# Band matmuls of a pooling layer: overlapping token tiles, token sums inside the projection, last squares from the accumulators

## Chip, cores and metric

The kernel runs on one core of one Trainium2 chip. The metric is the device time of one execution in microseconds. Three runs of the kernel before gave 1645.07, 1645.82 and 1648.28 us.

## The reference

Two transformer blocks follow one another on 256 tokens of 1024 features; the second puts 16 meta tokens ahead, so that it works on 272. The change touches its first mixer, a causal pooling over the last 2, 4, 8 or 16 tokens, one window for each group of 256 features:

```
def causal_multiscale_pool(h, w, b, scale):
    ...
    for g, win in enumerate(POOL_WINDOWS):
        lo = jnp.maximum(t + 1 - win, 0)
        cnt = (t + 1 - lo).astype(jnp.float32)
        pooled.append((csg[:, 1:, g] - csg[:, lo, g]) / cnt[None, :, None])
    pooled = jnp.stack(pooled, axis=2)
    diff = (pooled - hg).astype(h.dtype)
    y = jnp.einsum('blgc,gcd->blgd', diff, w) + b
    return y.reshape(bsz, L, D) * scale
```

`h` is the RMS norm of the state, and the state gets the RMS norm of the result added. Feed-forward layers (SwiGLU) stand before and behind.

## The kernel before

The state lies transposed: `X` (`x_state`) has the features on the partitions, in 8 tiles of 128, and the tokens in the free dimension. Every weight chunk comes from HBM into `w_raw` (two buffers, loaded by SyncE), is split by ScalarE into a rounded high part (`split`, L1194) and by VectorE into the rest (`split`, L1682), and each product is three f32r matmuls (high by high, high by low, low by high). SyncE loads a chunk when the split of the chunk before the last is done. Each engine's program is written out by hand, and the engines wait on one another's semaphores, so the order of the text is the order of the work on each engine.

The pool layer stands between two feed-forward layers. Its own steps are these.

- The state is multiplied by the gain and split into `XH` and `XL` (`xg_high` on ScalarE, `xg_low` on VectorE); ScalarE squares the state, and VectorE folds the squares into `square_sum` (`fold_squares`, L1705).
- **The projection** (TensorE, L1011 to L1023) comes ahead of the pooling, since the two commute. For each of four groups `q` it has the tokens as the stationary operand, in the tiles `TOKENS` (L76): 0 to 127, 128 to 255, and the last 16. Each tile takes six matmuls with 256 columns; the 16-token tile goes to the bank `spare0`.
- **The token sums** (L1024 to L1027): three f32 matmuls of `square_sum` with a column of ones give each token's mean square as a column. `keep_busy` (L559) is a matmul of constants that nobody reads; it keeps TensorE at work. ScalarE takes logarithm and exponential (`tokens_root`), VectorE a Newton step (`tokens_rstd`), and the two scale the projected tokens into `Z` (`pool_mixed`), ScalarE the first and third tile, VectorE the second (L1548 to L1552, L2248 to L2251).
- **The band matmuls** (L1031 to L1042): for each group `j` and each half `m` of its features (128 at a time), `Z` is the stationary operand and a band matrix (`pool_band`, f32, loaded by DMA long before) the moving one. A token only changes columns at or behind its own, so the first tile is multiplied with columns 0 to 271, the second with 128 to 271, the third with 256 to 271, all accumulated in one bank.
- **Evacuation**: ScalarE scales and biases each group into `evac_a` (L1560) and squares that (L1570; the last group L1566 into `sqlast`, which raises `post_sq`). VectorE multiplies by the gain of the norm into `mixer_out` (L2259) and adds the squares to `square_sum`.
- **The closing norm**: TensorE does two keep-busy matmuls, then `sum_with_last` (L550): a column sum of `square_sum` (L553) and two of `sqlast` (L556), for which it waits on `post_sq`. ScalarE's logarithm (L1236) and VectorE's Newton step and residual (`post_norm`) follow, and then the next feed-forward layer.

Of the kernel before, what the change touches and what calls it, by code (L numbers as in the profile page):

```python
# [11 lines left out]
ACT = mybir.ActivationFunctionType  # L12
ALU = mybir.AluOpType
# [3 lines left out]
P = 128  # L17
D = 1024
KD = D // P
# [56 lines left out]
TOKENS = [(0, P), (P, P), (2 * P, META)]  # L76
BAND = sum(T2 - t0 for t0, _ in TOKENS)

# [24 lines left out]
def constants():  # L103
# [24 lines left out]
    for g, w in enumerate(WINDOWS):  # L128
        o = g * BAND
        for t0, nt in TOKENS:  # L130
            row = t0 + np.arange(nt)[:, None]
            mean = np.where((row <= col) & (row > col - w), 1.0 / np.minimum(col + 1, w), 0.0) - (row == col)
            band[0:nt, o:o + T2 - t0] = mean[:, t0:]
            o += T2 - t0
    return c, band
# [76 lines left out]
def two_blocks_kernel(nc, A, consts, window, out):  # L212
# [3 lines left out]
    with ctx:  # L216
# [48 lines left out]
        cosA, sinA, cosB, sinB = (place(n, [P, SEQ]) for n in ("cos_a", "sin_a", "cos_b", "sin_b"))  # L265
        lam = place("lambda_cols", [P, 8])
        rowsum = place("row_sums", [P, 4, 2])
        rowneg = place("row_neg_max", [P, 4, 2])
# [251 lines left out]
        def _(pe):  # L520
# [488 lines left out]
            for q in range(4):  # L1009
                pe.wait_ge(S["xg_ready"], n.add("xg_ready", 1 if q else 2))  # L1010
                for i, (t0, nt) in enumerate(TOKENS):  # L1011
                    c0 = q % 2 * 256
                    dst = acc[q // 2][:, i, c0:c0 + 256] if i < 2 else sp[0][0:META, q // 2, c0:c0 + 256]
                    for k in range(2 * q, 2 * q + 2):
                        hw, lw = cols(g.c0, k * 256, (k + 1) * 256)
                        t = slice(t0, t0 + nt)
                        pe.matmul(dst, XH[:, k, t], hw, start=k == 2 * q, stop=False)
                        pe.matmul(dst, XH[:, k, t], lw, start=False, stop=False)
                        ins = pe.matmul(dst, XL[:, k, t], hw, start=False, stop=k == 2 * q + 1)
                if q % 2:  # L1020
                    ins.then_inc(S["z_full"] if q == 1 else S["w_used"], 1)
                if q < 3:
                    keep_busy(normps, 1, 256)  # L1023
            pe.wait_ge(S["sq_read"], n.add("sq_read"))  # L1024
            for i in range(3):
                ins = pe.matmul(sp[1][:, 0, i:i + 1], sqsum[:, i * P:(i + 1) * P], ones[:, 0:1], start=True, stop=True)
            ins.then_inc(S["norm_sum"], 1)  # L1027
            keep_busy(sp[1][:, 1], 3)
            pe.wait_ge(S["window_in"], 32)
            for j, bank in enumerate((acc[0], sp[0], acc[1], acc[0])):  # L1030

                pe.wait_ge(S["z_act"], j // 2 + 1)
                pe.wait_ge(S["z_dve"], 1 if j == 0 else 2)
                if j == 3:
                    pe.wait_ge(S["act_evac"], g.r0 + 1)
                for m in range(2):
                    o, ch = j % 2 * BAND, j * 256 + m * P
                    for i, (t0, nt) in enumerate(TOKENS):
                        ins = pe.matmul(bank[:, m, t0:T2], Z[0:nt, i, ch:ch + P], band[j // 2][0:nt, o:o + T2 - t0],
                                        start=i == 0, stop=i == 2)  # L1040
                        o += T2 - t0
                ins.then_inc(S["pool_full"], 1)  # L1042
# [131 lines left out]
        def _(act):  # L1174
# [358 lines left out]
            for i in range(2):  # L1533
# [14 lines left out]
            act.activation(Z[:, 0, 0:512], acc[0][:, 0, :], ACT.Identity, scale=trstd[:, 0:1])  # L1548
            act.activation(Z[0:META, 2, 0:512], sp[0][0:META, 0, :], ACT.Identity, scale=trstd[0:META, 2:3])\
                .then_inc(S["z_act"], 1)  # L1550
            act.wait_ge(S["w_used"], g.c0 + 1)
            act.activation(Z[:, 0, 512:D], acc[1][:, 0, :], ACT.Identity, scale=trstd[:, 0:1]).then_inc(S["z_act"], 1)  # L1552
            for j, bank in enumerate((acc[0], sp[0], acc[1], acc[0])):
                act.wait_ge(S["pool_full"], j + 1)
                if j >= 2:
                    act.wait_ge(S["y_kept"], j - 1)
# [6 lines left out]
                ins.then_inc(S["act_evac"], 1)  # L1563
                act.wait_ge(S["act_evac"], g.r0 + j + 1)
                if j == 3:
                    act.activation(sqlast[:], ta[j % 2][:], ACT.Square, scale=D ** -0.5).then_inc(S["post_sq"], 1)  # L1566
                else:
                    par = n.add("squares") % 2
# [90 lines left out]
        def _(dve):  # L1659
# [402 lines left out]
            pb, ps_, sub_ = GAIN["pool_b_2"], GAIN["pool_scale_2"], GAIN["attn_subln_2"]  # L2062
            link(dve.tensor_tensor(gain[:, pb:pb + KD], gain[:, pb:pb + KD], gain[:, ps_:ps_ + KD], ALU.mult))
            link(dve.tensor_scalar(gain[:, sub_:sub_ + 1], gain[:, sub_:sub_ + 1], 1.0 - LAMBDA_INIT, None, ALU.mult))

# [164 lines left out]
            for q, (a, b) in enumerate(FINE):  # L2230
# [19 lines left out]
            dve.tensor_scalar(Z[:, 1, 512:D], acc[1][:, 1, :], trstd[:, 1:2], None, ALU.mult)  # L2250
            dve.tensor_scalar(Z[0:META, 2, 512:D], sp[0][0:META, 1, :], trstd[0:META, 2:3], None, ALU.mult)\  # L2251
                .then_inc(S["z_dve"], 1)
# [162 lines left out]
```

## Time and profile before

| | |
|---|---|
| median of three runs | 1645.82 us |
| span of the profiled execution, first to last instruction | 1639.2 us |
| median less that span | 6.6 us |
| TensorE matmul busy, weight load busy | 1596.5 us (97%), 1522.2 us (93%) |
| VectorE, ScalarE busy | 1011.4 us (62%), 763.7 us (47%) |
| mean granted TensorE clock | 0.997 of full speed |
| HBM read | 250.90 MB |

The page gives one profiled execution by its span; its device time is that span and the few microseconds around it. Matmuls are pipelined and their ends are modelled, so that a busy TensorE may still be waiting; starts are better to go by than ends. A chain follows the last instruction back to what released it, step by step, so time that is not on it was covered by something else.

### The profile page before, as it was taken

To read this page: it belongs to the slowest core of one execution; us is meant where nothing else is said; L and a number is where in the kernel's file an instruction comes from. 1 tells how busy PE (TensorE), PEld (TensorE's weight loads), DVE (VectorE), ACT (ScalarE), POOL (GpSimd) and SP (SyncE) were. 2 spreads that over 40 slices of the span, in tenths; PEclk is the share of its full clock that TensorE was granted. 3 is DMA by queue.
4 is the path that set the end of the run, shared out by engine and by line. 5 is a ranking of instruction groups with operands and counts; after the bars stand their busy time and mean duration, and the time that the engine had idled before them with its cause. 6 is when DMAs were issued, how large, how long until landed. Compare 5 with 4: busy or idle time off the path is not lost.

```text
span 1639.2 us, 31001 instructions
## 1 busy us (share of the span) xinstructions
PE 1596.5 (97%) x12665; PEld 1522.2 (93%) x12665; DVE 1011.4 (62%) x1239; ACT 763.7 (47%) x1004; POOL 22.7 (1%) x40
## 2 busy tenths in 40 slices
PE   7989999998999999999999999999999999999999
PEld 5969999998999998999978999989999898889998
DVE  7786665567666546565457665466664656676653
ACT  4345554447555435434445444344443435654443
POOL 0000000013000000000000000000000000000000
PEclk9999999999999999999999999999999999999999
DMA  6701566644266665556622556635567352246673
GB/s 165 184 27 56 180 200 182 196 142 122 78 180 197 188 185 167 176 163 198 183 77 87 174 178 200 182 103 180 179 188 194 102 184 78 78 129 190 194 212 96
DMA packets 347111, 253.03 MB, mean 154 GB/s; under 512 B 32622, under 2 KB 345868, under 8 KB 347036
## 3 DMA queue, kind: packets, MB, share of 16 engines
q1 hardware_dynamic: 345424, 250.00, 51.8%
q10 hardware_dynamic: 1612, 1.97, 0.4%
q8 instruction: 54, 0.88, 0.2%
q14 instruction: 21, 0.17, 0.0%
HBM read 250.90 MB, written 1.05 MB: 154 GB/s over the span
## 4 chain that ended last, share of the span: by engine, by line
PE 86%; DVE 8%; ACT 3%; DMA 2%; issue 1%; SPq 0%; ACTq 0%; DVEq 0%
PE acc L537 25%; PE acc L539 25%; PE acc L538 25%; DVE w_low L1682 2%; ACT w_high L1194 1%; PE acc L562 1%; PE spare L735 1%; PE acc L767 1%; DMA w_raw<-in_ffn_w_dram 1%; PE spare L562 1%; PE acc L753 1%; DVE x_state L1892 1%; DVE xg_low L1726 1%; DVE evac_a L1890 1%; PE acc L1089 1%
## 5 line engine op out<-in xcount | busy, mean ns | idle before, releaser
L1682 DVE TENSOR_TENSOR w_low<-w_raw,w_high 128x2048 fp32r<-128x2048 f32 (+2 forms) x222 | 528.7, 2381 | 379.4 <-ACT w_high L1194 379.4
L1194 ACT ACTIVATE w_high<-w_raw 128x2048 fp32r<-128x2048 f32 (+2 forms) x222 | 441.4, 1988 | 612.9 <-PE acc L539 580.2
L537 PE MATMUL acc<-xg_high,w_high 128*128 128x272 f32 (+2 forms) x2320 | 663.3, 286 | 8.1 <-DVE xg_low L1726 4.4
L538 PE MATMUL acc<-xg_low,w_high 128*128 128x272 f32 (+2 forms) x2320 | 654.6, 282 | 0.0
L539 PE MATMUL acc<-xg_high,w_low 128*128 128x272 f32 (+2 forms) x2320 | 654.6, 282 | 0.0
L537 PEld LDWEIGHTS acc<-xg_high,w_high 128*128 128x128 f32 (+1 forms) x2320 | 435.4, 188 | 20.0 <-issue 9.3
L538 PEld LDWEIGHTS acc<-xg_low,w_high 128*128 128x128 f32 (+1 forms) x2320 | 435.4, 188 | 2.4 <-issue 1.7
L539 PEld LDWEIGHTS acc<-xg_high,w_low 128*128 128x128 f32 (+1 forms) x2320 | 435.4, 188 | 0.2
L537 PE MATMUL acc<-hidden_high,w_high 128*128 128x256 f32 (+1 forms) x1216 | 342.4, 282 | 2.8 <-DVE w_low L1682 2.8
L539 PE MATMUL acc<-hidden_high,w_low 128*128 128x256 f32 (+1 forms) x1216 | 341.7, 281 | 0.0
L538 PE MATMUL acc<-hidden_low,w_high 128*128 128x256 f32 (+1 forms) x1216 | 341.7, 281 | 0.0
L537 PEld LDWEIGHTS acc<-hidden_high,w_high 128*128 128x128 f32 x1216 | 228.8, 188 | 3.8 <-DVE w_low L1682 2.0
L539 PEld LDWEIGHTS acc<-hidden_high,w_low 128*128 128x128 f32 x1216 | 228.8, 188 | 0.0
L538 PEld LDWEIGHTS acc<-hidden_low,w_high 128*128 128x128 f32 x1216 | 228.6, 188 | 0.0
L1909 DVE TENSOR_TENSOR evac_a<-acc,rstd 128x544 f32<-128x544 f32 (+1 forms) x44 | 31.5, 716 | 38.9 <-PE acc L539 38.8
L1917 DVE TENSOR_TENSOR evac_b<-acc,evac_a 128x544 f32<-128x544 f32 (+1 forms) x44 | 31.5, 716 | 35.4 <-PE acc L539 35.0
L562 PE MATMUL spare<-constants,ones 128*128 128x512 f32 (+1 forms) x120 | 49.5, 546 | 1.0 <-DMA constants<-in_constants_dram 1.0
L1199 ACT ACTIVATE xg_high<-x_state,gains 128x272 fp32r<-128x272 f32 (+1 forms) x72 | 33.6, 507 | 28.1 <-DVE x_state L1892 20.9
L562 PEld LDWEIGHTS spare<-constants,ones 128*128 128x128 f32 x120 | 22.0, 194 | 18.5 <-issue 16.4
L537 PE MATMUL acc<-out_high,w_high 128*128 128x256 f32 x128 | 36.3, 283 | 0.5 <-DVE out_low L2015 0.5
L539 PE MATMUL acc<-out_high,w_low 128*128 128x256 f32 x128 | 36.1, 282 | 0.0
L538 PE MATMUL acc<-out_low,w_high 128*128 128x256 f32 x128 | 35.7, 279 | 0.0
(296 smaller groups left out, 1448.2 us busy)
## 6 DMA issues: line engine op xcount, KB each, us to landing
w_raw<-in_ffn_w_dram SPq DMA_DIRECT2D x88, 1024.0 KB, 5.3
w_raw<-in_ffn_w_dram SPq DMA_DIRECT2D x32, 1408.0 KB, 7.0
w_raw<-in_mlp_w_up_dram SPq DMA_DIRECT2D x32, 1024.0 KB, 5.7
w_raw<-in_mlp_w_down_dram SPq DMA_DIRECT2D x32, 1024.0 KB, 5.6
w_raw<-in_attn_w_qkv_dram SPq DMA_DIRECT2D x12, 1024.0 KB, 5.1
w_raw<-in_a_w_in_dram SPq DMA_DIRECT2D x18, 256.0 KB, 4.3
w_raw<-in_a_w_in_dram SPq DMA_DIRECT2D x4, 1024.0 KB, 8.0
w_raw<-in_a_w_out_dram SPq DMA_DIRECT2D x4, 1024.0 KB, 5.1
```

The source lines that it names most:

```text
L537: pe.matmul(dst, high_w, high, start=first, stop=False)
L538: pe.matmul(dst, high_w, low, start=False, stop=False)
L539: return pe.matmul(dst, low_w, high, start=False, stop=last)
L562: pe.matmul(bank[:, 0:width], ones[:], cst[:, 0:width], start=True, stop=True)
L735: ins = pe.matmul(sp[p % 2][:, c, 0:k.shape[1]], q, k, start=True, stop=not masked(p))
L753: ins = pe.transpose(acc[0][0:nk, p % 2, slot * P:(slot + 1) * P], Pr[p % 2][:, c, k0:k0 + nk], ident)
L767: ins = pe.matmul(acc[1][:, p % 2, c * w:(c + 1) * w], PT[p % 2][0:nk, slot, :], v, start=first, stop=last)
L1194: act.activation(whi[slot(c)][:, 0:SIZES[c]], raw[c % 2][:, 0:SIZES[c]], ACT.Copy).then_inc(S["w_high"], 1)
L1199: ins = act.activation(XH[:, k, 0:T], src[:, k, T0:T0 + T], ACT.Identity, scale=gain[:, gcol + k:gcol + k + 1])
L1682: dve.tensor_tensor(wlo[slot(c)][:, s], raw[c % 2][:, s], whi[slot(c)][:, s].bitcast(F32), ALU.subtract)\
L1909: dve.tensor_tensor(z, acc[(g.u0 + j) % 2][:, :, 0:T], across(rstd[:, 0:T], 2), ALU.mult)\
L1917: dve.tensor_tensor(a, acc[(g.u0 + j + 1) % 2][:, :, 0:T], q, ALU.mult).then_inc(S["dve_evac"], 1)
```

## The change

The token tiles of the layer are cut anew. The third tile begins at token 224 and has 48 tokens, the second begins at 112, so that each output column finds all tokens of its window in one tile: columns 0 to 127, 128 to 239 and 240 to 271 take one band matmul each, with no accumulation. The projection's tiles are cut in the same way. The three token sums are written ahead of the third tile's six matmuls in the last group, and one of three keep-busy matmuls behind goes. ScalarE squares the last group straight from the accumulators, with scaled copies of gain and bias (`lastpool`) that VectorE makes at the start of the program, and evacuates it afterwards.

```diff
-BAND = sum(T2 - t0 for t0, _ in TOKENS)
+BANDS = [(0, P, 0, P), (112, P, P, 112), (224, 48, 240, 32)]
+BAND = sum(nc_ for _, _, _, nc_ in BANDS)
+LAST = BANDS[2][1]
...
+        lastpool = place("last_pool_gains", [P, 4])
...
-                for i, (t0, nt) in enumerate(TOKENS):
+                for i, (t0, nt, _, _) in enumerate(BANDS):
+                    if q == 3 and i == 2:
+                        pe.wait_ge(S["sq_read"], n.add("sq_read"))
+                        for b, (s0, _, _, _) in enumerate(BANDS):
+                            ins = pe.matmul(sp[1][:, 0, b:b + 1], sqsum[:, s0:s0 + P], ones[:, 0:1], start=True, stop=True)
+                        ins.then_inc(S["norm_sum"], 1)
                     c0 = q % 2 * 256
-                    dst = acc[q // 2][:, i, c0:c0 + 256] if i < 2 else sp[0][0:META, q // 2, c0:c0 + 256]
+                    dst = acc[q // 2][:, i, c0:c0 + 256] if i < 2 else sp[0][0:LAST, q // 2, c0:c0 + 256]
...
-            pe.wait_ge(S["sq_read"], n.add("sq_read"))
-            for i in range(3):
-                ins = pe.matmul(sp[1][:, 0, i:i + 1], sqsum[:, i * P:(i + 1) * P], ones[:, 0:1], start=True, stop=True)
-            ins.then_inc(S["norm_sum"], 1)
-            keep_busy(sp[1][:, 1], 3)
+            keep_busy(sp[1][:, 1], 2)
...
-                    for i, (t0, nt) in enumerate(TOKENS):
-                        ins = pe.matmul(bank[:, m, t0:T2], Z[0:nt, i, ch:ch + P], band[j // 2][0:nt, o:o + T2 - t0],
-                                        start=i == 0, stop=i == 2)
-                        o += T2 - t0
+                    for i, (_, nt, c0, nc_) in enumerate(BANDS):
+                        ins = pe.matmul(bank[:, m, c0:c0 + nc_], Z[0:nt, i, ch:ch + P], band[j // 2][0:nt, o:o + nc_],
+                                        start=True, stop=True)
+                        o += nc_
...
-            act.activation(Z[0:META, 2, 0:512], sp[0][0:META, 0, :], ACT.Identity, scale=trstd[0:META, 2:3])\
+            act.activation(Z[0:LAST, 2, 0:512], sp[0][0:LAST, 0, :], ACT.Identity, scale=trstd[0:LAST, 2:3])\
...
+                if j == 3:
+                    for m in range(2):
+                        ins = act.activation(sqlast[:, m, :], bank[:, m, 0:T2], ACT.Square,
+                                             scale=lastpool[:, m:m + 1], bias=lastpool[:, 2 + m:3 + m])
+                    ins.then_inc(S["post_sq"], 1)
...
-                act.wait_ge(S["act_evac"], g.r0 + j + 1)
-                if j == 3:
-                    act.activation(sqlast[:], ta[j % 2][:], ACT.Square, scale=D ** -0.5).then_inc(S["post_sq"], 1)
-                else:
+                if j < 3:
+                    act.wait_ge(S["act_evac"], g.r0 + j + 1)
...
+            for q, col in enumerate((ps_, pb)):
+                link(dve.tensor_scalar(lastpool[:, 2 * q:2 * q + 2], gain[:, col + KD - 2:col + KD], D ** -0.5, None,
+                                       ALU.mult))
```

How the order moves shows on TensorE at the end of the projection (`w_high` and `w_low` the split weights, `xg_high` and `xg_low` the split state, `constants` with `ones` a keep-busy matmul; sizes are output partitions by columns). Before:

```order
L1019 MATMUL acc<-w_high_51,xg_low 128x256
L1017 MATMUL spare<-w_high_51,xg_high 16x256
L1018 MATMUL spare<-w_low_53,xg_high 16x256
L1019 MATMUL spare<-w_high_51,xg_low 16x256
L1017 MATMUL spare<-w_high_51,xg_high 16x256
L1018 MATMUL spare<-w_low_53,xg_high 16x256
L1019 MATMUL spare<-w_high_51,xg_low 16x256
L1026 MATMUL spare<-ones,square_sum 128x1 x3
L562 MATMUL spare<-constants,ones 128x512 x3
L1039 MATMUL acc<-pool_band_126,pool_mixed 128x272
L1039 MATMUL acc<-pool_band_126,pool_mixed 128x144
L1039 MATMUL acc<-pool_band_126,pool_mixed 128x16
```

and in the changed program:

```order
L1028 MATMUL acc<-w_high_51,xg_low 128x256
L1019 MATMUL spare<-ones,square_sum 128x1 x3
L1026 MATMUL spare<-w_high_51,xg_high 48x256
L1027 MATMUL spare<-w_low_53,xg_high 48x256
L1028 MATMUL spare<-w_high_51,xg_low 48x256
L1026 MATMUL spare<-w_high_51,xg_high 48x256
L1027 MATMUL spare<-w_low_53,xg_high 48x256
L1028 MATMUL spare<-w_high_51,xg_low 48x256
L566 MATMUL spare<-constants,ones 128x512 x2
L1044 MATMUL acc<-pool_band_127,pool_mixed 128x128
L1044 MATMUL acc<-pool_band_127,pool_mixed 128x112
L1044 MATMUL acc<-pool_band_127,pool_mixed 128x32
```

The three sums went ahead of the third tile's six matmuls, one keep-busy matmul went, and the band matmuls have fewer columns.

On ScalarE the last two groups (`evac_a` the evacuation) stood like this before:

```order
L1560 ACTIVATE evac_a_74<-acc,gains 128x272 x2
L1570 ACTIVATE squares<-evac_a_74 128x544
L1560 ACTIVATE evac_a_75<-acc,gains 128x272 x2
L1566 ACTIVATE squares<-evac_a_75 128x544
```

and now:

```order
L1570 ACTIVATE evac_a_74<-acc,gains 128x272 x2
L1578 ACTIVATE squares<-evac_a_74 128x544
L1562 ACTIVATE squares<-acc,last_pool_gains 128x272 x2
L1570 ACTIVATE evac_a_75<-acc,gains 128x272 x2
```

The last squares went ahead of the last evacuation, in two pieces that read the accumulators.

## Rows read from the trace of the kernel before

**Rows 1.** The page: the span, and the chain that ended last.
```profile
span 1639.2 us, 31001 instructions
...
PE 86%; DVE 8%; ACT 3%; DMA 2%; issue 1%; SPq 0%; ACTq 0%; DVEq 0%
```

**Rows 2.** Chain across the pool layer: start us, us, what.
```profile
856.53 0.56 PE spare L1026 x6
...
859.77 2.38 PE acc L1039 x12
...
869.48 1.91 PE spare L562 x4
...
871.85 0.93 PE spare L556 x4
...
872.81 0.50 ACT rstd_guess L1236
```

**Rows 3.** Timelines of VectorE, TensorE, ScalarE: start us, us, engine, line, operation [idle before].
```profile
854.05 0.44 DVE L1714 TENSOR_TENSOR square_sum<-squares 128x272 f32<-128x272 f32 x1
...
855.67 0.28 PE L1017 MATMUL spare<-w_high,xg_high 128*16 128x256 f32 x1
...
856.37 0.72 PE L1026 MATMUL spare<-ones,square_sum 128*128 128x1 f32 x6
...
857.13 0.26 ACT L1359 ACTIVATE tokens_guess<-spare,epsilon 128x3 f32<-128x3 f32 x1 [3.73 <-PE spare L1026]
...
858.32 0.69 ACT L1548 ACTIVATE pool_mixed<-acc,tokens_rstd 128x512 f32<-128x512 f32 x1 [0.70 <-DVE tokens_rstd L1758]
858.91 0.66 ACT L1549 ACTIVATE pool_mixed<-spare,tokens_rstd 16x512 f32<-16x512 f32 x1
```

**Rows 4.** TensorE timeline in slices of 0.01 us: passes of one piece of bands.
```profile
860.86 0.50 PE L1039 MATMUL acc<-pool_band,pool_mixed 128*128 128x272 f32 x1
...
861.20 0.39 PE L1039 MATMUL acc<-pool_band,pool_mixed 128*128 128x272 f32 x1
...
861.43 0.41 PE L1039 MATMUL acc<-pool_band,pool_mixed 128*128 128x144 f32 x2
...
861.76 0.28 PE L1039 MATMUL acc<-pool_band,pool_mixed 16*128 16x16 f32 x1
...
862.08 0.50 PE L1039 MATMUL spare<-pool_band,pool_mixed 128*128 128x272 f32 x1
```

**Rows 5.** Weight loads, then matmuls, in the attention layer of the second block.
```profile
1391.75 0.94 PEld L1089 LDWEIGHTS acc<-c_v,probs_T 128*128 128x128 f32 x6
...
1392.39 0.37 PE L1089 MATMUL acc<-c_v,probs_T 16*128 16x128 f32 x1
...
1392.81 0.49 PE L1066 MATMUL spare<-c_k,c_q 64*128 64x272 f32 x1
```

**Rows 6.** ScalarE and VectorE timelines during the band matmuls.
```profile
864.63 1.05 ACT L1560 ACTIVATE evac_a<-spare,gains 128x272 f32<-128x272 f32 x2 [0.71 <-PE spare L1039]
...
870.60 0.66 ACT L1566 ACTIVATE squares<-evac_a 128x544 f32<-128x544 f32 x1
...
865.71 0.63 DVE L2259 TENSOR_SCALAR mixer_out<-evac_a,gains 128x272 f32<-128x272 f32 x2 [0.84 <-ACT evac_a L1560]
```

**Rows 7.** VectorE and TensorE timelines at the start of the program.
```profile
31.09 0.17 DVE L2063 TENSOR_TENSOR gains<-gains 128x8 f32<-128x8 f32 x1
31.29 0.15 DVE L2064 TENSOR_SCALAR gains<-gains 128x1 f32<-128x1 f32 x1
31.67 0.42 DVE L1748 TENSOR_SCALAR variance<-spare 128x256 f32<-128x256 f32 x1 [0.23 <-ACT rstd_guess L1236]
...
36.00 0.39 PE L537 MATMUL acc<-xg_high,w_high 128*128 128x256 f32 x1 [0.20 <-DVE w_low L1682]
```

**Rows 8.** Windows: stretch us, its length, busy us of each engine, granted clock.
```profile
90.00:95.00 5.00, 3.19 (x20) 1.58 (x22) 4.61 (x12) 2.77 (x5) 0.00 (x0) 0.93 0.00 0
...
859.60:869.40 9.80, 9.80 (x49) 7.76 (x48) 7.53 (x16) 5.65 (x10) 0.00 (x0) 1.00 0.33 107
```

More of the change, by code:

```diff
@@ L129, in constants @@
         o = g * BAND
-        for t0, nt in TOKENS:
+        for t0, nt, c0, nc_ in BANDS:
             row = t0 + np.arange(nt)[:, None]
             mean = np.where((row <= col) & (row > col - w), 1.0 / np.minimum(col + 1, w), 0.0) - (row == col)
-            band[0:nt, o:o + T2 - t0] = mean[:, t0:]
-            o += T2 - t0
+            assert t0 == 0 or t0 <= c0 - w + 1
+            band[0:nt, o:o + nc_] = mean[:, c0:c0 + nc_]
+            o += nc_
     return c, band
@@ L1037, in _ @@
                     o, ch = j % 2 * BAND, j * 256 + m * P
-                    for i, (t0, nt) in enumerate(TOKENS):
-                        ins = pe.matmul(bank[:, m, t0:T2], Z[0:nt, i, ch:ch + P], band[j // 2][0:nt, o:o + T2 - t0],
-                                        start=i == 0, stop=i == 2)
-                        o += T2 - t0
+                    for i, (_, nt, c0, nc_) in enumerate(BANDS):
+                        ins = pe.matmul(bank[:, m, c0:c0 + nc_], Z[0:nt, i, ch:ch + P], band[j // 2][0:nt, o:o + nc_],
+                                        start=True, stop=True)
+                        o += nc_
                 ins.then_inc(S["pool_full"], 1)
@@ L2250, in _ @@
             dve.tensor_scalar(Z[:, 1, 512:D], acc[1][:, 1, :], trstd[:, 1:2], None, ALU.mult)
-            dve.tensor_scalar(Z[0:META, 2, 512:D], sp[0][0:META, 1, :], trstd[0:META, 2:3], None, ALU.mult)\
+            dve.tensor_scalar(Z[0:LAST, 2, 512:D], sp[0][0:LAST, 1, :], trstd[0:LAST, 2:3], None, ALU.mult)\
                 .then_inc(S["z_dve"], 1)
```

## The prediction

> **What bounds the kernel now.** I read the page first. The profiled execution has a span of 1639.2 us, and the chain of work that ended last lies on TensorE for 86% of it [rows 1]; the three runs have a median of 1645.82 us, so 6.6 us lie outside the span, and I take them as unchanged. A change in one layer counts only where it shortens that chain, so the second view is the chain across the pool layer [rows 2]. It stays on TensorE from the token sums at 856.53 to the logarithm of the closing norm at 872.81: six records of token sums (0.56 us; three matmuls, since an f32 matmul shows as two passes), keep-busy, the band matmuls from 859.77 to 869.48 (9.71 us; 24 matmuls, 48 records), keep-busy again, and six records of column sums. The third view is the timeline around the norm of the tokens [rows 3]. It adds one thing to the chain, which goes from the token sums through keep-busy to the bands: the second scaled piece of Z on ScalarE began at 858.91 with 0.66 us to run, so it ended at 859.57. Keep-busy, six passes of 512 columns at 0.43 us (0.23 us for 272, from [rows 4]) behind sums that began at 856.37 and took 0.56, ends at 859.53. The two end together, and whatever moved only one of them would gain nothing. The fourth view is the band matmuls one pass at a time [rows 4].
>
> **Token sums moved into the projection.** The three sums (six passes) go ahead of the last six matmuls of the last group, which are those of the third token tile. These six start at 855.67, and the first sum behind them at 856.37 [rows 3]. So the sums start 0.70 us earlier. They need the folded squares from VectorE, which end at 854.49 [rows 3], 1.2 us ahead of the new place: no wait is put into the projection, and the six matmuls queued behind the sums are not held. ScalarE sits idle 3.73 us until the sums are there; its root, VectorE's Newton step and the scaling of Z (which waited 0.70 us for that step) follow one from the other, and these 3.2 us move up whole, to an end at 858.87. TensorE meanwhile does the sums (0.56 us), the six matmuls (0.70) and two keep-busy matmuls instead of three (1.72), from 855.67 to 858.65, so Z now ends last, 0.2 us behind. Gain: **0.70 us**. What it can be at least and at most: zero if something other than the sums set Z's start (but its row names the Newton step), 0.86 us if keep-busy alone held the bands. The third piece of Z has 48 rows instead of 16; these operations run along their 512 elements, and the 16-row piece took as long (0.66 us) as a 128-row one (0.69 us), so that costs nothing; the 48-wide weights of the six matmuls stay below the 128-wide ones of the matmuls before, which keep the same pace.
>
> **One band matmul for each output column.** For each 128 channels TensorE had passes of 272, 272, 144, 144, 16 and 16 columns. In [rows 4] these take 0.34 and 0.23 us for the two of 272, 0.33 for the 144 pair, 0.32 for the 16 pair: 1.22 us, where 0.11 us of the first pass (0.34 - 0.23) is a weight load that nothing hides after the change from 16 rows to 128. The new passes are 128, 128, 112, 112 on 128 rows, then 32 and 32 on 48 rows. The kernel already has nearly this sequence in its attention layer: two f32 matmuls of 128 columns on 128 rows and one on 16 rows [rows 5]. From the first weight load at 1391.75 to that of the 16-row pair at 1392.39 it takes 0.64 us, and the pair 0.42 us until the next load. The pair of 32 columns lies between the 0.32 us of 16 columns and this 0.42 us of 128; by columns 0.33. So 0.64 + 0.33 = 0.97 us in place of 1.22, and eight such pieces (four groups, two halves) save 8 x 0.25 = **2.0 us**; against the chain's 9.71 us it is 9.71 - 7.76 = 1.95, which I take. The ends: 0.64 + 0.42 gives 1.3 us, and if the columns alone counted, 160 fewer columns in two passes at 0.23 us per 272 save 0.27 us a piece, 2.2 us.
>
> At the pass of 272 columns the second one starts 0.34 us after the first load and the next matmul 0.23 us later [rows 4], so the 0.11 us of a weight load is hidden between passes on the same rows. The Trainium skill, TensorE: Matmul & The Clock Gate, Part 3, says that a weight load overlaps a running matmul only where the row group differs; by that every pass would pay its load before and after the change alike, the saving would be the columns alone, and the sum below would end at 1643.1 instead of 1643.3 us. The rows speak for the hidden load.
>
> ScalarE's share per group is 1.05 us for two evacuations and 0.66 us for the squares, and it then waits 0.71 us for TensorE [rows 6]; with groups every 2.43 us (a quarter of 9.71) it is held 1.72. A group will come every 1.94 us, so that wait shrinks to 0.2 us and the work still fits. VectorE waits 0.84 us in each group for the evacuation [rows 6], which leaves 0.35; its weight split ahead of the first group moves up with Z.
>
> **Last squares from the accumulators.** ScalarE makes the last squares first, in two pieces of some 0.52 us, and evacuates afterwards. They are ready about 1.2 us after the last band matmul (869.48) instead of 1.8 (the old ones began at 870.60 and took 0.66). But TensorE has two keep-busy matmuls and the first column sum to do first, which end at 871.85 [rows 2], 0.6 us after the old squares were ready. I cost this edit at **nothing**: the keep-busy that hides it is unchanged. The evacuation of the last group ends 1.05 us later, about 2.2 us behind the last matmul, and VectorE's scaling (0.63) by 2.9; VectorE is not asked for the variance before ScalarE's logarithm has ended, 3.8 us behind. Without that cover up to 0.6 us would be gained, and nothing lost.
>
> **Two small operations at the start.** VectorE makes the scaled gains in two more linked operations of a kind that starts every 0.20 us. Behind them it had been idle 0.23 us for ScalarE [rows 7], so 0.40 - 0.23 = **0.17 us** goes into the first rstd and the weight split that TensorE waited for at 36.00; from there on TensorE is the chain, so nothing gives it back (0 to 0.40 as ends).
>
> Sum: -0.70 - 1.95 + 0 + 0.17 = -2.5 us, a span of 1636.7 and **1643.3 us**, 0.15% less. What comes after the layer starts earlier by as much, its weight loads too, since each is released by the split of the chunk before.
>
> A measurement of this kernel tells about 0.2% (3.3 us) from no change; the three runs alone differ by that much. The forecast is a gain below that line.
>
> **Rivals.**
> 1. The change from 16 rows to 48 does away with the stall at the row change. Six passes would then run at the 0.11 us of hidden loads, about 0.68 us a piece instead of 0.97. ScalarE's 1.72 us per group would then bind and the last squares would count: first group ready at 858.97 + 1.36 = 860.3, three groups of ScalarE to 865.5, the last squares to 866.6, two column sums (0.93) to 867.5 instead of 872.8; less 0.17 that is a gain of 5.1, 1640.7 us. Against it: the 64-row load that follows the 16-row pair in the attention layer also starts only 0.42 us after that pair's own load, though it has other rows to go to [rows 5], so it is the change that stalls and not the 16. The Trainium skill, TensorEngine Tiling (Array Packing), Tiling Modes, says that a change of tiling mode drains the engine; the trace agrees.
> 2. The change of rows costs more with 48 than with 16. If the last pair of a piece took what the pair behind a change of rows takes now, 0.34 + 0.23 = 0.57 us [rows 4], a piece would cost 0.64 + 0.57 = 1.21 us, the bands would save nothing, and the change 0.70 - 0.17 = 0.5 us: 1645.3 us. Against it: the 16-row pair with all of 128 columns takes 0.42 us [rows 5].
> 3. Slower: the clock. TensorE loses 0.86 us of keep-busy and then idles some 0.2 us for Z. Early in this program, where TensorE is busy for 3.19 of 5 us, the mean granted clock falls to 0.93, while across the bands it is 1.00 with TensorE busy 9.80 of 9.80 us [rows 8]. If it fell to the lower level of 1.2 GHz here, the bands would take 7.8 us more, and the 3.3 us of keep-busy and column sums behind them twice as long: 11.1 - 2.5 = 8.6 us more, 1654.4. It decides where the idle of 0.2 us turns into one of microseconds, and no row points to that.
>
> **How the numbers follow.** The forecast and its bounds (the ends of its terms together: a gain of 0.9 to 3.7 us): 0.80. Rival 1: 0.08. Rival 2: 0.09. Rival 3: 0.03. Of the forecast's share a quarter may still be measured beyond 3.3 us, since the runs scatter by as much: 0.08 + 0.20 = 0.28 for faster by over 0.2%; 0.69 for within; 0.03 for slower. The range goes from rival 1 to just past rival 2, 1640.7 to 1645.6.
>
> **What would show it.** In the changed profile: token sums ahead of six matmuls with 48-wide weights; the first band matmul about 0.7 us sooner after the projection began; four groups in 7.8 us; the last squares done 0.6 us before TensorE asks for them with keep-busy before it unchanged; 3.4 us from the last band matmul to the logarithm, as before. Wrong would be: groups of 2.2 us or more (rival 2), under 1.8 (rival 1), a clock below 1.00 in the layer (rival 3), a wait for squares inside the projection, or a gain or loss outside the pool layer larger than 0.5 us.

## The result

The changed kernel takes 1638.77 us (median of 20 runs, 1634.39 to 1642.83), the kernel before beside it 1644.17 us (20 runs, 1638.98 to 1648.37, the three that the prediction knew among them). The medians differ by 5.4 us. The ratio on record is 0.9973 [0.9962, 0.9985], that is 4.4 us less [2.5, 6.2], and the ratio with its interval is what this text goes by. The forecast was 1643.3 us, with 1640.7 as its lower end.

The profiled execution has a span of 1632.5 us and a device time of 1634.39 us, so 1.9 us lie outside the span, and 1.9 to 2.1 us in all 20 runs, of which it is the fastest. Its span is 6.7 us shorter than that of the execution before. The logarithm rows of the closing norms cut both into the same three pieces. Here is the chain of waits across the pool layer of the changed kernel (start us, us, what; it answers to [rows 2]):

```profile
852.30 0.58 PE spare L1019 x6
...
854.10 0.69 ACT pool_mixed L1553
854.79 0.58 ACT pool_mixed L1554
855.37 0.09 issue
855.46 1.97 PE acc L1044 x12
857.42 1.93 PE spare L1044 x12
859.35 3.85 PE acc L1044 x24
863.20 1.91 PE spare L566 x4
865.12 0.46 PE spare L557 x2
865.58 0.93 PE spare L560 x4
866.51 0.02 issue
866.53 0.50 ACT rstd_guess L1241
```

The bands take 7.74 us (855.46 to 863.20) where they took 9.71, and the sums stand ahead of the six 48-wide matmuls. The chain now passes through ScalarE's second piece of Z, 0.09 us before the first band matmul. The same layer in ScalarE's timeline (the brackets hold the idle time before an operation and its releaser), which answers to [rows 3, 6]:

```profile
836.40 0.49 ACT L1241 ACTIVATE rstd_guess<-spare,epsilon 128x272 f32<-128x272 f32 x1 [0.44 <-PE spare L560]
...
854.10 0.69 ACT L1553 ACTIVATE pool_mixed<-acc,tokens_rstd 128x512 f32<-128x512 f32 x1 [0.70 <-DVE tokens_rstd L1766]
854.69 0.67 ACT L1554 ACTIVATE pool_mixed<-spare,tokens_rstd 48x512 f32<-48x512 f32 x1
...
859.39 1.05 ACT L1570 ACTIVATE evac_a<-spare,gains 128x272 f32<-128x272 f32 x2 [0.19 <-PE spare L1044]
...
863.24 1.05 ACT L1562 ACTIVATE squares<-acc,last_pool_gains 128x272 f32<-128x272 f32 x2 [0.19 <-PE acc L1044]
...
866.53 0.49 ACT L1241 ACTIVATE rstd_guess<-spare,epsilon 128x272 f32<-128x272 f32 x1 [1.30 <-PE spare L560]
```

And VectorE's wait in a group, the longest of the last ones:

```profile
862.39 0.63 DVE L2270 TENSOR_SCALAR mixer_out<-evac_a,gains 128x272 f32<-128x272 f32 x2 [0.32 <-ACT evac_a L1570]
```

From logarithm to logarithm the layer takes 866.53 - 836.40 = 30.13 us. Before, the row that answers to the first one starts at 840.02, and with 872.81 from [rows 2] that is 32.79 us. The layer gives 2.66 us. Behind it both programs need nearly the same time to the end, 766.39 and 765.97 us. Ahead of it the changed one is 3.62 us faster, although nothing there is changed but a smaller load of the band matrix and the two small operations at the start, and with those TensorE starts 0.22 us later (VectorE's and TensorE's timelines, which answer to [rows 7]):

```profile
31.34 0.37 DVE L2073 TENSOR_SCALAR last_pool_gains<-gains 128x2 f32<-128x2 f32 x2
...
31.93 0.42 DVE L1756 TENSOR_SCALAR variance<-spare 128x256 f32<-128x256 f32 x1
...
36.22 0.38 PE L541 MATMUL acc<-xg_high,w_high 128*128 128x256 f32 x1 [0.20 <-DVE w_low L1690]
```

Most of the rest is the clock. In the windows view the column behind the five engines is the granted TensorE clock; first the execution before, in two attention layers ahead of the pool layer:

```profile
95.00:100.00 5.00, 5.00 (x23) 4.16 (x22) 4.55 (x20) 0.00 (x0) 0.00 (x0) 0.72 0.00 0
388.00:394.00 6.00, 3.27 (x20) 3.10 (x19) 2.88 (x2) 4.44 (x7) 0.00 (x0) 0.78 0.42 146
394.00:400.00 6.00, 5.56 (x33) 4.20 (x33) 4.79 (x10) 4.00 (x16) 0.00 (x0) 0.94 0.37 131
```

and the same stretches of time in the changed kernel (in the last two its work stands some 1.6 to 3 us earlier):

```profile
95.00:100.00 5.00, 5.00 (x29) 4.36 (x28) 4.55 (x19) 0.00 (x0) 0.00 (x0) 1.00 0.00 0
388.00:394.00 6.00, 4.10 (x28) 3.10 (x26) 4.95 (x7) 3.94 (x10) 0.00 (x0) 1.00 0.62 209
394.00:400.00 6.00, 5.95 (x44) 5.33 (x44) 4.99 (x13) 5.34 (x20) 0.00 (x0) 1.00 0.09 32
```

Before, the clock was at its lower level, 1.2 GHz, for part of each of these stretches, after waits of TensorE (busy 3.27 of 6 us in the second, 3.19 of 5 just ahead of the first, [rows 8]); afterwards it was at 2.4 GHz throughout, though TensorE's busy time there had gaps as well (4.10 of 6 us). What each fall cost shows on ScalarE. Ahead of its first softmax row behind the first stretch it is idle for 10.03 us before and 8.54 us afterwards:

```profile
104.57 0.37 ACT L1379 ACTIVATE probs<-spare,row_neg_max 128x128 f32<-128x128 f32 x1 [10.03 <-DVE row_neg_max L1981]
...
103.28 0.37 ACT L1384 ACTIVATE probs<-spare,row_neg_max 128x128 f32<-128x128 f32 x1 [8.54 <-DVE row_neg_max L1989]
```

Across the second fall the same two of its operations stand 9.62 us apart before (387.48 and 397.10) and 8.17 us afterwards (385.88 and 394.05). So the two falls, which one execution had and the other had not, took 1.49 and 1.45 us, 2.9 of the 3.6 us. Another 0.6 us lie where the granted clock is 1.00 in both: from one weight split to the third behind it ScalarE needs 18.03 us before (546.35 to 564.38) and 17.42 us afterwards (543.31 to 560.73), and no run shows why. What had to be found out is how much of the 4.4 us is the layer, and whether the change moves the clock or chance does.

### The profile page after: what moved, and what is told of

The parts are those of the page before. It is cut to its first block, busy times and chain, and to the rows that moved or that the text cites. A ratio compares the mean times of both kernels' runs of the same rounds, so it can differ in the third digit from the quotient of the medians.

```text
span 1632.5 us, 30999 instructions
## 1 busy us (share of the span) xinstructions
PE 1590.4 (97%) x12663; PEld 1517.9 (93%) x12663; DVE 1011.2 (62%) x1241; ACT 763.9 (47%) x1005; POOL 23.5 (1%) x40
## 4 chain that ended last, share of the span: by engine, by line
PE 86%; DVE 8%; ACT 3%; DMA 2%; issue 1%; SPq 0%; ACTq 0%; DVEq 0%
PE acc L541 26%; PE acc L543 25%; PE acc L542 25%; DVE w_low L1690 2%; ACT w_high L1199 1%; PE acc L566 1%; PE acc L771 1%; PE spare L739 1%; DMA w_raw<-in_ffn_w_dram 1%; PE acc L757 1%; DVE x_state L1900 1%; DVE xg_low L1734 1%; DVE evac_a L1898 1%; PE spare L604 1%; PE spare L566 1%
```

## The experiments

Each kernel was run 12 times (the last one 6) beside the kernel before on the same chip, in five sets, in which the kernel before had medians of 1642.38, 1641.62, 1644.55, 1642.67 and 1643.10 us. "Equal clock" is the time at a mean clock of 0.996: over all these runs one straight line per kernel and chip, with a slope in common, gives 1.15 us (standard error 0.04) for each 0.001 of mean granted clock. The levels have a standard error of about 0.5 us (0.3 to 0.4 in the first two rows, 0.7 in the last). The layer is measured from logarithm to logarithm in the profiled execution; "fall" marks one in which the clock went to its lower level at the layer's projection, which makes the layer 1.5 to 1.6 us longer (30.13 and 31.63 us for the changed kernel).

| kernel | median us | ratio to before | mean clock | equal clock us | layer us |
|---|---|---|---|---|---|
| before (151 runs) | 1641.6 to 1644.6 | | 0.9943 to 0.9955 | 1641.4 to 1642.4 | 32.79 |
| changed (20 runs) | 1638.77 | 0.9973 [0.9962, 0.9985] | 0.9966 | 1639.4 | 30.13 |
| again | 1639.08 | 0.9975 [0.9959, 0.9991] | 0.9961 | 1639.6 | 31.63 (fall) |
| bands | 1640.75 | 0.9987 [0.9975, 1.0000] | 0.9955 | 1640.2 | 32.37 (fall) |
| sums | 1645.63 | 1.0023 [1.0008, 1.0038] | 0.9923 | 1641.1 | 33.58 (fall) |
| sums_again | 1644.90 | 1.0010 [0.9990, 1.0031] | 0.9932 | 1642.0 | 33.72 (fall) |
| squares | 1641.47 | 1.0006 [0.9987, 1.0024] | 0.9953 | 1642.0 | 32.84 |
| tail1 | 1637.04 | 0.9975 [0.9957, 0.9993] | 0.9962 | 1638.3 | 30.73 (fall) |
| rows128 | 1640.70 | 0.9983 [0.9966, 1.0000] | 0.9936 | 1637.3 | 29.88 (fall) |
| rows128_tail1 | 1639.14 | 0.9976 [0.9958, 0.9994] | 0.9941 | 1637.0 | 29.89 (fall) |
| sums_delay1 | 1642.75 | 0.9987 [0.9969, 1.0005] | 0.9949 | 1641.2 | 33.70 (fall) |
| rows128_delay1 | 1636.73 | 0.9964 [0.9944, 0.9983] | 0.9961 | 1638.2 | 28.37 |
| before_delay3 | 1646.38 | 1.0014 [0.9994, 1.0033] | 0.9948 | 1644.9 | 32.85 |
| after_delay2 | 1643.03 | 1.0000 [0.9980, 1.0020] | 0.9947 | 1641.1 | 30.10 |
| before_fill | 1640.10 | 0.9983 [0.9967, 0.9998] | 0.9963 | 1640.8 | 34.37 (fall) |
| after_fill | 1637.31 | 0.9965 [0.9949, 0.9980] | 0.9969 | 1638.6 | 31.65 (fall) |
| sums_fill | 1639.53 | 0.9984 [0.9967, 1.0001] | 0.9961 | 1640.4 | 33.69 (fall) |
| rows128_fill | 1634.01 | 0.9954 [0.9939, 0.9969] | 0.9979 | 1636.7 | 28.36 |
| rows128_fill_pool7 | 1633.19 | 0.9939 [0.9919, 0.9959] | 0.9977 | 1635.5 | 28.37 |

Three theories stood against each other, and the expectations letter them. By A the change acts in the pool layer alone, and the rest is chance of the clock, which any execution may have. By B it also saves some 2 us outside the layer by its own work. By C the clock's falls depend on where the work comes in time, so that an edit anywhere moves them. In the runs on single edits, A also stands for the forecast's mechanism.

**again.** The changed kernel itself, a second time.

> The changed kernel once more. Theory A (the change acts in the pool layer alone; what else the two profiles differ by is the clock of the execution): the layer, from the logarithm ahead of it to the logarithm behind it, takes 30.1 us again (32.8 before), the two attention layers take whatever the granted clock makes of them, and the ratio to the kernel before lies nearer to 0.9985 (2.5 us) than 0.9973. Theory B (the change also saves some 2 us elsewhere, for instance by moving buffers and the first VectorE operations): the ratio stays at 0.9973 or below, and the stretch ahead of the layer is some 2 to 3.6 us shorter than before at the same granted clock.

The gain came again, 0.9975 [0.9959, 0.9991], an interval that holds both A's 0.9985 and B's 0.9973. The layer took 31.63 us: this execution had a fall of the clock in the projection. Its windows:

```profile
842.00:845.50 3.50, 1.27 (x3) 0.20 (x2) 3.43 (x8) 2.01 (x4) 0.00 (x0) 1.00 0.00 0
845.50:849.00 3.50, 3.39 (x16) 3.36 (x17) 3.43 (x7) 2.55 (x6) 0.00 (x0) 0.51 0.00 0
849.00:852.50 3.50, 3.50 (x28) 3.40 (x27) 3.21 (x7) 3.29 (x4) 0.00 (x0) 1.00 0.02 5
```

And TensorE's first matmul of the projection in the timeline of the same execution:

```profile
845.61 0.55 PE L1026 MATMUL acc<-w_high,xg_high 128*128 128x256 f32 x1 [2.34 <-DVE xg_low L1734]
```

TensorE waits 2.34 us for VectorE's split of the state ahead of the projection, and the clock falls as it resumes. The wait is as long in the changed kernel's first profile, where the clock stayed up. The same wait thus costs 1.5 us in one execution and nothing in another.

**bands.** Only the new tiles; sums, keep-busy and last squares as before.

```diff
-BAND = sum(T2 - t0 for t0, _ in TOKENS)
+BANDS = [(0, P, 0, P), (112, P, P, 112), (224, 48, 240, 32)]
+BAND = sum(nc_ for _, _, _, nc_ in BANDS)
...
-                        ins = pe.matmul(bank[:, m, t0:T2], Z[0:nt, i, ch:ch + P], band[j // 2][0:nt, o:o + T2 - t0],
-                                        start=i == 0, stop=i == 2)
+                        ins = pe.matmul(bank[:, m, c0:c0 + nc_], Z[0:nt, i, ch:ch + P], band[j // 2][0:nt, o:o + nc_],
+                                        start=True, stop=True)
```

> Only the overlapping token tiles; sums behind the projection, three keep-busy matmuls and the last squares as before, no extra gains. Theory A: four groups in 7.7 to 7.8 us, the layer 1.95 us shorter than before (30.8 us), nothing outside it, ratio 0.9988. Theory B: the same in the layer, and also nothing outside, if the start operations are the cause; 2 us outside if the smaller band load is.

**sums**, and the same kernel later as **sums_again**. Only the place of the sums and two keep-busy matmuls for three, with the old tiles.

```diff
+                    if q == 3 and i == 2:
+                        pe.wait_ge(S["sq_read"], n.add("sq_read"))
...
-            keep_busy(sp[1][:, 1], 3)
+            keep_busy(sp[1][:, 1], 2)
```

> Only the token sums ahead of the last six matmuls of the projection, with two keep-busy matmuls behind. Theory A: layer 0.70 us shorter than before (32.1 us), bands 9.7 us, ratio 0.9996. Rival: keep-busy and not Z held the bands, then 0.86 us.

> The sums alone once more; the first time its median was 3 us above the kernel before, at a mean granted clock of 0.992 where the kernel before had 0.9955. Theory A with chance: the mean clock comes back to 0.9955 and the ratio to 0.9996. Theory C (where the work stands in time sets how often the clock is lowered, and this program stands badly): the mean clock is 0.992 again and the ratio 1.002.

**squares.** Only the last squares from the accumulators and the two operations at the start.

```diff
+                if j == 3:
+                    for m in range(2):
+                        ins = act.activation(sqlast[:, m, :], bank[:, m, 0:T2], ACT.Square,
+                                             scale=lastpool[:, m:m + 1], bias=lastpool[:, 2 + m:3 + m])
+                    ins.then_inc(S["post_sq"], 1)
```

> Only the last squares from the accumulators, with the two start operations and their buffer. Theory A: layer 32.8 us as before, since two keep-busy matmuls cover the squares; up to 0.2 us lost at the start, ratio 1.0000 to 1.0001. Theory B: the time before the layer is 2 us or more shorter at the same clock, ratio 0.9988.

Compared like with like, the three parts are what the prediction made them. With a fall in the layer the kernel before takes 34.37 us (before_fill, whose layer is the old one): bands 32.37 is 2.0 us less, sums 33.58 is 0.8 less and 33.72 is 0.65 less. Without a fall squares takes 32.84 against 32.79. But sums was slower as a whole, clearly the first time and within its interval the second, at the lowest mean clocks of the study (0.9923, 0.9932), and at equal clock it is not. By these ratios a part that saves 0.7 us in its layer cost 4.5 and 2.3 us elsewhere. The profiled execution of sums_again, one of its slowest, shows one place: the attention layer of the second block took 76.6 us (from its first row maximum to the logarithm behind it), with 17.1 us at the lower clock, where it takes 69.0 to 69.3 in executions without a fall there.

**tail1.** The changed kernel with one keep-busy matmul behind the bands.

```diff
-            keep_busy(sp[1][:, 0], 2)
+            keep_busy(sp[1][:, 0], 1)
```

> The changed kernel with one keep-busy matmul instead of two behind the last band matmul. Theory A (these two cover the last squares): TensorE comes to the column sums 0.86 us sooner, the squares from the accumulators are ready 1.2 us behind the last band matmul, so the layer loses about 0.6 to 0.86 us: 29.3 to 29.5 us. Rival (something else holds the closing norm): 30.1 us.

The layer takes 30.73 us with a fall, 0.9 less than again's 31.63: the whole of the keep-busy that went (two passes of 0.43 us, [rows 4] and the prediction). So the new squares still come in time under one keep-busy matmul. The old ones, ready only 0.6 us before TensorE asked for them ([rows 2, 6]), would by that estimate come 0.3 us late, so the edit would be worth something there; no run has the old squares with one keep-busy matmul.

**rows128.** The third tile with 128 rows, so that no matmul in a piece changes the number of rows.

```diff
-BANDS = [(0, P, 0, P), (112, P, P, 112), (224, 48, 240, 32)]
+BANDS = [(0, P, 0, P), (112, P, P, 112), (144, P, 240, 32)]
```

> The changed kernel with a third token tile of 128 tokens (144 to 271) instead of 48, so that no band matmul changes the row count; columns and results are the same. Theory A (the stall in each piece comes from the change of rows): a piece of six passes falls from 0.97 us to about 0.68, a group to about 1.4, so ScalarE's 1.72 us per group sets the pace from then on; the layer 28.3 to 28.7 us instead of 30.1. Rival (the stall is the price of the short last pair itself): group stays at 1.94 us and the layer at 30.1.

In the layer this is the prediction's first rival. The bands of the same edit in rows128_fill, whose layer had no fall:

```profile
856.46 1.50 PE L1044 MATMUL acc<-pool_band,pool_mixed 128*128 128x128 f32 x12
857.79 1.50 PE L1044 MATMUL spare<-pool_band,pool_mixed 128*128 128x128 f32 x12
859.13 2.84 PE L1044 MATMUL acc<-pool_band,pool_mixed 128*128 128x128 f32 x24
861.81 1.96 PE L566 MATMUL spare<-constants,ones 128*128 128x512 f32 x4
864.05 0.72 PE L557 MATMUL spare<-square_sum,ones 128*128 128x272 f32 x2 [0.28 <-DVE square_sum L1711]
```

With the same columns the bands take 5.35 us (856.46 to 861.81) where the same timeline of the changed kernel has 7.67 (855.46 to 863.13), or 0.67 us a piece, where the rival had 0.68. So 48 rows in place of 128 cost 0.29 us in each piece. Three intervals share it with some 0.09 us each. The last 128-row pass of the first piece, the 48-row pair and the pass behind it start at 855.85, 856.05, 856.19 and 856.39 us, against 856.85, 856.97, 857.01 and 857.12 us with 128 rows throughout. The Trainium skill, TensorEngine Tiling (Array Packing), Tiling Modes, says that a change of the tiling mode drains TensorE; this pair of runs agrees, where a change of rows is taken as one, with 0.09 us at each of two changes. The third interval lies between two passes on the same 48 rows, so the change of rows is not the whole price. The layer gains only 1.77 us of the 2.32 (28.36 for 30.13), because TensorE's column sum then waits for VectorE's fold of the squares. The rival had named ScalarE for that.

In the whole, rows128 was no faster than the changed kernel, at a mean clock of 0.9936. Its profiled execution shows a wait in the last attention layer, in TensorE's timeline:

```profile
1396.22 0.55 PE L1083 MATMUL acc<-constants,probs 128*128 128x128 f32 x3 [1.31 <-DVE probs L2316]
```

And what followed, in the windows:

```profile
1394.00:1398.00 4.00, 2.69 (x15) 1.94 (x14) 3.85 (x13) 1.69 (x7) 0.00 (x0) 0.84 0.00 0
1398.00:1402.00 4.00, 4.00 (x14) 3.02 (x13) 1.33 (x7) 1.66 (x7) 0.00 (x0) 0.50 0.00 0
1402.00:1406.00 4.00, 4.00 (x14) 3.01 (x13) 1.22 (x5) 1.02 (x5) 0.00 (x0) 0.50 0.00 0
1406.00:1410.00 4.00, 4.00 (x17) 3.45 (x16) 2.29 (x5) 2.09 (x5) 0.00 (x0) 0.50 0.02 4
1410.00:1414.00 4.00, 4.00 (x9) 2.15 (x9) 2.15 (x7) 1.71 (x6) 0.00 (x0) 0.53 0.00 0
1414.00:1418.00 4.00, 4.00 (x29) 3.40 (x28) 1.47 (x2) 2.49 (x2) 0.00 (x0) 1.00 0.00 0
```

One wait of 1.31 us, in code that no edit touches, and then the lower clock for 17 us in which TensorE is busy throughout. In the changed kernel's profile the same wait left the clock at 1.00:

```profile
1394.00:1398.00 4.00, 2.69 (x17) 2.12 (x16) 3.81 (x13) 2.02 (x10) 0.00 (x0) 1.00 0.00 0
1398.00:1402.00 4.00, 4.00 (x27) 3.26 (x26) 2.40 (x10) 2.18 (x10) 0.00 (x0) 1.00 0.00 0
```

**rows128_tail1.** Both edits together.

> Both of the above: no change of rows and one keep-busy matmul behind the bands. ScalarE's last squares end last now: layer 28.0 to 28.5 us, some 2 us under the changed kernel and 4.5 under the kernel before at equal clock, if the granted clock stays as it is.

The layer stays at 29.89 us: behind 128-row bands VectorE's fold of the squares sets the end, and not ScalarE's last squares as expected, so thinner keep-busy only makes TensorE wait longer for it (1.15 us, against 0.29 in rows128).

**The place of the work.** Keep-busy matmuls put into the projection of the last attention layer, one (0.86 us) in sums_delay1 and rows128_delay1, two in after_delay2, three in before_delay3, move what follows in time and nothing else.

```diff
+                if j == 5:
+                    keep_busy(sp[0][:, 1], 1)
```

> The kernel with the sums alone, and one keep-busy matmul (0.86 us) that nobody reads in the middle of the QKV projection, where TensorE is never idle; it only moves the attention layer behind it later. Theory C (where the last attention layer stands in time decides how long it runs at the lower clock; in two of the traces that layer ran 17 us at half clock and took 76.6 instead of 69 us): the mean clock rises from 0.992 to 0.995 or more, and the median falls by about 2 us although there is more work. Theory A with chance: the clock stays where chance puts it and the median rises by 0.9 us.

> The kernel with three 128-row token tiles, and the same delay of 0.86 us in the QKV projection. Theory C: mean clock from 0.9936 to 0.996, the attention layer near 69 us, median 1638 us (from 1640.7), which would be 4 us under the kernel before. Theory A with chance: 0.9 us more, 1641.6 us.

> The kernel before with three such keep-busy matmuls (2.57 us) in the QKV projection. By work alone it is 2.6 us slower (ratio 1.0016). Theory C: this puts the attention layer where it stood in the runs with the long stretches of lower clock, so the mean clock falls to 0.993 or below and the loss is 4 us or more (ratio 1.0025 and up).

> The changed kernel with two of them (1.71 us). By work alone 1.7 us more than the changed kernel (about 1640.5, ratio to before 0.999). Theory C: long stretches of lower clock in the attention layer, mean clock 0.994 or below, about 1643 us, as slow as the kernel before or slower.

Added work made sums 2.2 to 2.9 us and rows128 4.0 us faster (medians, each on another chip than its first run), at mean clocks higher by 0.0017 to 0.0026, and made the changed kernel 4 us slower for 1.7 us of work. That is for C. before_delay3 is against it: it was to come out at 1.0025 or more at a clock of 0.993 or less, and came at 1.0014 [0.9994, 1.0033] and 0.9948, where its 2.57 us of work alone make 1.0016. With ranges this wide the four settle nothing between place and chance. They do speak against B. Up to the pool layer before_delay3 is the kernel before, and with one fall of the clock ahead it reaches the logarithm at 837.40 us; variants of the changed kernel with one fall there reach it at 837.37 (rows128_fill), 838.35 (rows128_delay1) and 839.10 us (tail1).

**The wait filled.** Two keep-busy matmuls of 256 columns in the wait of 1.3 us in the last attention layer (piece 14 of 16), covered, so that they lengthen nothing:

```diff
+                    if p == N - 3:
+                        pe.wait_ge(S["c_probs"], p - 1)
+                        keep_busy(acc[0][:, p % 2], 2, 256)
```

> The kernel before with two keep-busy matmuls of 256 columns (0.86 us) in the last attention layer, where TensorE waits 1.30 us for VectorE's joined probabilities of the 14th piece; the work and its order are otherwise the same, and the wait covers them. Theory C (the lower clock in that layer begins in this gap): the mean clock rises from 0.995 to 0.997 or more, the layer keeps to 69 to 70 us, and the median falls by 1 us or more although nothing is taken away. Theory A with chance: same clock, same time.

> The changed kernel with the same filling. Theory C: with that layer's clock held in both, the difference to the filled kernel before is the work of the pool layer and the start alone, 2.5 us (1.9 to 3.1), instead of the 4.4 us measured without filling. Rival (the change saves 4.4 us by its own work): 4 us or more is left.

> The sums alone with the filling. Theory C: the mean clock goes from 0.9923 and 0.9932 to the filled kernel before's, and the time to 0.5 to 0.7 us under the filled kernel before. Theory A with chance: 1645 us again.

> Three 128-row token tiles with the filling. Theory C: no long stretch of lower clock in the last attention layer (it was 17 us in this program's trace), mean clock 0.996 or more instead of 0.9936, and a median of 1636 to 1637 us, about 4 us under the filled kernel before. Theory A with chance: 1640.7 us as it was.

TensorE's timeline of rows128_fill at that wait:

```profile
1395.00 0.55 PE L1083 MATMUL acc<-constants,probs 128*128 128x128 f32 x3 [0.40 <-DVE probs L2319]
```

The wait is 0.40 us, and all four profiles with the fill have the attention layer at 69.1 to 69.3 us, with no fall. Of the 14 profiles without it, each with the wait of 1.3 us, eight had the lower clock in this layer, for 3.4 to 17.1 us; of the five with it, the one of the next run included, none had. By chance alone that would come about once in 70 times, an estimate from 6 in 14. All four kernels became faster than without it, the changed one by 1.5 to 1.8 us, sums by more than 5 us and rows128 by nearly 7 (medians, not all on the same chip). With the fill on both sides, the changed kernel is 1637.31 against 1640.10 us: 2.8 us less (by the means 2.85, with a 95% interval of 1.7 either way). That comparison leaves the largest fall out, and it agrees with the forecast's 2.5, though its interval just reaches 4.4 as well. sums_fill is 0.57 us under before_fill by the median, its layer 33.69 for 34.37 us, and has lost its loss.

**rows128_fill_pool7.** Two more keep-busy matmuls ahead of the pool projection, in the wait of 2.34 us.

```diff
-            keep_busy(sp[0][:, 0], 5)
+            keep_busy(sp[0][:, 0], 7)
```

> Three 128-row tiles, the filling in the last attention layer, and seven keep-busy matmuls instead of five ahead of the pool layer's projection, where TensorE waits 2.34 us for the first low part; the two more (1.72 us) lie inside that wait. In eight of the traces so far the clock is lower for 3.4 us at the start of this projection, and the layer is 1.5 us longer for it. Theory C: the projection keeps the full clock, the layer stays at 28.4 us, mean clock 0.998, median about 1633 to 1634 us. Rival (the fall has another cause than that gap): the stretch at the lower clock is there as often, median 1634 to 1635 us.

TensorE's timeline at that wait:

```profile
843.09 0.35 PE L1026 MATMUL acc<-w_high,xg_high 128*128 128x256 f32 x1 [0.62 <-DVE xg_low L1737]
```

The wait is 0.62 us, the clock in the layer stays at 1.00, and the six runs lie between 1632.61 and 1636.25 us. It beats both kernels: 1633.19 us, 0.9939 [0.9919, 0.9959] of the one before. Whether the two matmuls keep the clock up here is not shown: all 18 profiles taken earlier have the wait of 2.3 us, and eleven of them a fall at this place (the expectation has eight), seven not, rows128_fill among them, so one more without it tells little.

## Why the prediction was wrong

- **Token sums, -0.70 us.** Held. From the logarithm ahead to the first band matmul 19.75 us became 19.06. Z ends last, some 0.2 us behind keep-busy, as forecast.
- **Bands, -1.95 us.** Held: 7.74 us in the chain where the forecast had 7.76, so the 48-row pair costs what lay between the 16-row rows. Rival 2 (nothing saved) fell, and rival 1's mechanism exists, as rows128 shows, but 48 rows do not do away with it.
- **Last squares, 0.** Held, under the cover that was named. One number in the list of what would show it was wrong: TensorE asks 1.3 us after they are ready (864.29 to 865.58), not 0.6, which was the lead of the old squares; the forecast's own terms make 1.2.
- **Start, +0.17 us.** 0.22.
- **ScalarE and VectorE in the groups.** ScalarE's wait fell to 0.19 us (0.2 forecast), VectorE's to 0.32 and 0.21 (0.35).
- **The step that failed: all time outside the pool layer is taken as unchanged.** The prediction says so of the "6.6 us" outside the span, and it counts a gain outside the layer of more than 0.5 us as a sign of being wrong. Ahead of the layer the profiled pair differs by 3.62 us, 2.9 of them by two falls of the clock. Executions of one kernel differ by 5 us and more either way with their clock, which falls behind waits of TensorE in the attention layers and ahead of the projection. At equal clock the change is worth 1.8 to 3.0 us; the sum's 2.5 stands within that. The rest of the 4.4 us goes with the mean clock, 0.9966 and 0.9961 against 0.9943 to 0.9955: 0.0006 to 0.0023 by 1.15 us per 0.001 makes 0.7 to 2.6 us. Rival 3 looked for the clock only inside the layer, and only as a loss.
- **The base that went with it.** Only 2.0 us lie outside the span (1.8 to 2.2 in every run on record, of either kernel), not 6.6. So the profiled execution had taken some 1641.2 us, and 1645.82 belongs to a slower one. The median of three was also 1.65 us above that of 20. Of the miss, 1643.3 - 1638.77 = 4.5 us, this base makes 1.65 us, and the 5.4 us between the medians in place of 2.5 make 2.9. From the right median the same sum ends at 1641.7 and its lower end at 1639.0, still above the 1638.77 measured, so the base alone does not explain the miss. To a gain measured beyond 0.2% the prediction had given 0.28.

What stays open is why the changed kernel's clock is higher. Over all its 32 runs the mean clock is 0.9964, against 0.9949 in the 151 runs of the kernel before: 0.0015 more, with a 95% interval of 0.0006 either way. By 1.15 us per 0.001 that is 1.7 us, and with the sum's 2.5 it comes near the 4.4. The 24 runs of sums lie below it, at 0.9928, by 0.0022 with 0.0016 either way. So scatter between executions alone does not make these differences, and the program has a part in them. Which part it is, the runs don't show: bands and squares by themselves left the clock where it was (0.9955, 0.9953), filled waits took the largest fall away, and the four delays don't show that the place of the work decides it.

The Trainium skill, TensorE: Matmul & The Clock Gate, Part 3, ties the overlap of a weight load to another row group; by that, as the prediction works it out, the bands would have saved 2.2 us and ended at 7.5, an estimate. The 7.74 us measured lie too near to tell. The passes on 128 rows do tell, and against that rule: with 0.11 us for each load and 0.23 us for 272 columns ([rows 4]), the 48 passes of rows128_fill would take 9.0 us if each paid both, an estimate, and they took 5.35. So a load is hidden behind a pass on the same rows, as the prediction's rows had it.

## What to carry over

Before a sum is made on a profile, find that execution's own device time: here the time outside the span is 2.0 us in every run, and the rest of a larger difference is another execution. Where an edit is worth 0.2%, as here, measure its layer between two fixed rows of the trace, compare executions with the clock at the same level in it, and look at the mean granted clock of all runs before believing a median. A wait of TensorE off the edited path can cost more than the edit saves, and covered matmuls in it are nearly free: here they lengthened no layer. In these bands short matmuls that all have 128 rows were cheaper than a sequence with 48-row ones in it.

## What was not expected of the hardware

- After a wait of 1.31 us the granted clock was at 0.50 for 17.1 us, with TensorE busy in all of it, which made a layer of 69.0 to 69.3 us last 76.6; the same wait left the clock at 1.00 in six of 14 profiles. With two matmuls of 256 columns in the wait (0.86 us, covered) none of five profiles had the loss.
- More rows were cheaper: a third tile with 128 rows instead of 48, with the same 32 columns, made each piece 0.67 us for 0.96. Some 0.09 us of that lay between two passes on the same 48 rows, where the rows do not change.
